# Six subtractions of the second mixer move from VectorE to GpSimd in a split-precision transformer kernel

**Trace summary.** How to read it: one execution, slowest core, us unless ns; L and a number is a source line. 1 busy time by engine, 2 the same in 40 slices (tenths; PEclk the granted TensorE clock), 3 DMA queues, 4 the chain that set the end, 5 groups by cost and what they waited for, 6 DMA issues and landing times.

```text
span 1118.6 us, 20482 instructions
## 1 busy us (share of the span) xinstructions
PE 1065.1 (95%) x8612; PEld 1036.1 (93%) x8612; DVE 733.0 (66%) x991; ACT 551.1 (49%) x663; POOL 55.9 (5%) x50
## 2 busy tenths in 40 slices
PE   3989999999999999999999999999599999999997
PEld 3989999999997899999999998988598999999997
DVE  5798666444567787676555668799856568445463
ACT  4856564443447455454444447894444226444341
POOL 3440000000000000000000000130000000000000
PEclk9999999999999999999999999999899999999999
DMA  9423346555763746556565536233000137655511
GB/s 298 156 76 113 114 151 226 177 177 178 295 186 113 222 155 207 171 151 226 165 196 180 181 104 207 76 128 100 1 1 1 39 116 252 193 179 174 180 71 38
DMA packets 119040, 167.17 MB, mean 149 GB/s; under 512 B 5825, under 2 KB 99649, under 8 KB 118593
## 3 DMA queue, kind: packets, MB, share of 16 engines
q1 hardware_dynamic: 117264, 165.85, 46.1%
q10 hardware_dynamic: 1712, 0.43, 0.2%
HBM read 165.23 MB, written 1.05 MB: 149 GB/s over the span
## 4 chain that ended last, share of the span: by engine, by line
PE 81%; DVE 13%; issue 3%; ACT 2%; POOL 1%; DMA 1%; DVEq 0%; SPq 0%; ACTq 0%; POOLq 0%
PE banks L1984 23%; PE banks L1986 23%; PE banks L1985 23%; DVE sb_w_low L1222 3%; PE banks L2498 1%; PE banks L2575 1%; DVE sb_arena L1845 1%; DVE sb_state L1842 1%; PE banks L2563 1%; DVE sb_arena L1269 1%; POOL sb_arena L593 1%; DMA sb_x<-in_x_t 1%; PE banks L2154 1%; PE banks L2378 1%; ACT sb_w_high L661 1%
## 5 line engine op out<-in xcount | busy, mean ns | idle before, releaser
L1222 DVE TENSOR_TENSOR sb_w_low<-sb_raw,sb_w_high 128x2048 fp32r<-128x2048 f32 x148 | 339.1, 2295 | 247.8 <-ACT sb_w_high L661 247.7
L1984 PE MATMUL banks<-sb_act_high,sb_w_low 128*128 128x256 f32 x1376 | 396.7, 288 | 20.8 <-DVE sb_w_low L1242 17.4
L661 ACT ACTIVATE sb_w_high<-sb_raw 128x2048 fp32r<-128x2048 f32 x148 | 281.9, 1911 | 269.0 <-PE banks L1986 268.9
L1986 PE MATMUL banks<-sb_act_high,sb_w_high 128*128 128x256 f32 x1376 | 390.7, 284 | 0.0
L1985 PE MATMUL banks<-sb_act_low,sb_w_high 128*128 128x256 f32 x1376 | 388.3, 282 | 0.0
L1984 PEld LDWEIGHTS banks<-sb_act_high,sb_w_low 128*128 128x128 f32 x1376 | 261.1, 190 | 24.8 <-issue 18.3
L1985 PEld LDWEIGHTS banks<-sb_act_low,sb_w_high 128*128 128x128 f32 x1376 | 263.0, 191 | 0.5 <-issue 0.2
L1986 PEld LDWEIGHTS banks<-sb_act_high,sb_w_high 128*128 128x128 f32 x1376 | 259.7, 189 | 0.0
L1984 PE MATMUL banks<-sb_hidden_high,sb_w_low 128*128 128x256 f32 x896 | 254.4, 284 | 0.6 <-DVE sb_hidden_low L1668 0.6
L1986 PE MATMUL banks<-sb_hidden_high,sb_w_high 128*128 128x256 f32 x896 | 253.4, 283 | 0.0
L1985 PE MATMUL banks<-sb_hidden_low,sb_w_high 128*128 128x256 f32 x896 | 251.2, 280 | 0.0
(11 more groups left out here) (353 smaller groups left out, 1138.3 us busy)
## 6 DMA issues: line engine op xcount, KB each, us to landing
sb_raw<-in_ffn_w SPq DMA_DIRECT2D x64, 1024.0 KB, 5.3
sb_raw<-in_w_up SPq DMA_DIRECT2D x16, 1024.0 KB, 5.4
sb_raw<-in_w_down SPq DMA_DIRECT2D x16, 1024.0 KB, 4.9
sb_raw<-in_sgu_w_in SPq DMA_DIRECT2D x16, 1024.0 KB, 5.4
sb_raw<-in_rwkv_w_rkv SPq DMA_DIRECT2D x12, 1024.0 KB, 5.4
sb_raw<-in_w_in SPq DMA_DIRECT2D x8, 1024.0 KB, 7.1
sb_raw<-in_sgu_w_out SPq DMA_DIRECT2D x8, 1024.0 KB, 4.9
sb_raw<-in_w_out SPq DMA_DIRECT2D x4, 1024.0 KB, 5.3
```

The lines of the kernel that those rows point to most:

```text
L661: nc.scalar.activation(whi[s][:], raw[s][:], ACT.Copy).then_inc(hi_done, 1)
L1222: nc.vector.tensor_tensor(wlo[s][:], raw[s][:], f32(whi[s][:]), ALU.subtract).then_inc(lo_done, 1)
L1984: nc.tensor.matmul(dst, l_lo, r_hi, start=start, stop=False, **kw)
L1986: return nc.tensor.matmul(dst, l_hi, r_hi, start=False, stop=stop, **kw)
```

**Old kernel.**

- median of 3 runs: 1120.24 us (1119.56 to 1121.36)
- the profiled execution, its own time: 1120.45 us
- its span in the trace: 1118.6 us, mean granted clock 0.992
- TensorE / VectorE / ScalarE / GpSimd busy: 95% / 66% / 49% / 5%
- low parts on VectorE, line 1222, whole kernel: 148 of 2.295 us mean
- the 31 multiplications of the loop, line 1842: 11.5 us
- the 31 additions of the loop, line 1845: 11.9 us
- chain of waits, 725 to 840 us: VectorE line 1222 / 1845 / 1842: 19.6% / 10.7% / 10.0%
- TensorE busy in the 28th of 40 slices (783 to 811 us, counting from 0): 5 tenths

**Task.**

```python
xs = h[None] + xx[None] * mu[:, None, None, :]
rkv = jnp.einsum('pbtd,pde->pbte', xs[:3], w_rkv)      # r, k, v: three 1024x1024 products
...
y = _wkv7_scan(r_h, heads(decay), k_h, v_h, kk, kk * heads(a))   # S = S*w + sa*kka + v*k, per token
...
return y @ w_o                                          # output weights, 1024x1024
```

**Modification.** The six low parts of value units 10 and 11 and of the four output units are taken out of the VectorE program. Three of them stood inside the loop of 31 steps, one behind the transposes, and two behind the first masking of the level matrices. They are formed by GpSimd, one behind the other, once GpSimd has finished line 641 and VectorE the low part of value unit 9. The waits of the other engines on the counters stay.

```diff
-    BASE_LOWS = {8: U_RKV + 10, 15: U_RKV + 11, 24: U_WO}
@@ GpSimd
             for k in range(KT):
                 pool.wait_ge(xs_done, 16 + k + 1)
                 pool.wait_ge(a_hi, A_RWKV + 24 + k + 1)
                 pool.tensor_tensor(act_lo[:, k, :], RW.XS[:, k, :], f32(act_hi[:, k, :]), ALU.subtract)\
                     .then_inc(a_lo, 1)
+
+            pool.wait_ge(lo_done, U_RKV + 10)
+            for u in range(U_RKV + 10, U_WO + 4):
+                pool.wait_ge(hi_done, u + 1)
+                pool.tensor_tensor(wlo[u % RING][:], raw[u % RING][:], f32(whi[u % RING][:]), ALU.subtract)\
+                    .then_inc(lo_done, 1)
@@ VectorE
             for j in range(NB - 1):
 
-                if j in BASE_LOWS:
-                    low(BASE_LOWS[j])
                 if j == 6:
                     take_receptance(3)
...
             nc.vector.transpose(RW.WTB, RW.WB).then_inc(base_done, 1)
-            low(U_WO + 1)
-            dve.wait_ge(lo_done, U_WO + 2)
...
             take_l(0)
             for q in range(4):
                 p = q - 1
                 if q == 0:
-                    low(U_WO + 2)
-                    low(U_WO + 3)
                     dve.wait_ge(lo_done, U_WO + 4)
                 masked(q, "AK", RW.AK[q % 2], "upper_strict")
```

**Outcome.** New time over old: 1.015, so slower.

| | before | after |
|---|---|---|
| median (4 runs each) | 1120.11 us (1119.56 to 1121.36) | 1136.98 us (1136.07 to 1138.36) |
| profiled execution, its own time / span | 1120.45 / 1118.6 us | 1136.07 / 1134.2 us |
| mean granted clock | 0.992 | 0.983 |

The ratio is 1.015, with a 95% interval of 1.0137 to 1.0163: the change makes the kernel about 17 us slower. The span grew by 15.6 us.

What follows compares the result with a forecast made beforehand. VectorE was taken to bound the kernel from about 745 to 799 us. About 26 us of standing less 9 us gained made some 17 us, taken as 15 us more: 1135 us, range 1122 to 1143 us.

Steps and rivals of the forecast that it cites:

- VectorE, not TensorE, bounds this stretch: From about 745 to 799 us VectorE bounds the kernel, through the loop of 31 steps, the transposes and the low parts.
- VectorE waits out the whole GpSimd instruction: In the loop, one VectorE instruction gets through per GpSimd one; beside line 641 a 60-element step took 0.66 us.
- The price of one: 4.6 us for 2048 columns, by size from 1024 columns: A GpSimd subtraction of 2048 elements takes about 4.6 us, estimated by size from 2.39 us for 1024.
- Six instructions, about six short VectorE instructions let through, about 26 us of standing still: Six GpSimd subtractions take 27.6 us, nearly all beside the loop, letting through about six 0.3 us steps: about 26 us standing.
- The gain: 6.9 us in the loop and 2 us behind it: Three low parts leaving the loop give 6.9 us; three between transposes and first masks, 6.6 us, are credited 2: 9 us.
- Seventeen less a part for low parts that fall into gaps of the loop or behind it: Loss of 26 less 9, some 17 us, reduced to 15 us for low parts in loop gaps or behind the loop.
- TensorE has slack for the value units that come late because the receptance copy is held up: The stall delays the loop's last receptance copy, TensorE's next value unit and later high and low parts; TensorE has slack.
- The other side, large instructions not excluding each other, at 1111 us: Strongest opposing case: no exclusion between VectorE and GpSimd, the 9 us gained whole, 1111 us; chance of faster 0.12.
- Engines that merely share, each at half speed, for 5 to 8 us more: Alternative for VectorE beside GpSimd: both slowed to half, time still rises some 5 to 8 us; no separate chance given.

**Why the prediction was right, and where a step was off.**

The main cause of the measured 17 us: the loop of 31 dependent steps on VectorE sets the end of this stretch, and while GpSimd runs a subtraction of 128x2048 elements, one VectorE instruction of the loop stands until it ends. Six subtractions of 4.61 us made VectorE stand for 25.3 us, and the six low parts taken from VectorE gave back only about 9 us. Six GpSimd instructions of the same length added to the unchanged kernel, which nothing in the mixer waits for, made it slower by 24.8 us. The changed kernel with its six subtractions cut to 16 columns was 9.0 us faster than the kernel before.

- *VectorE, not TensorE, bounds this stretch.* Right. The 25.3 us on VectorE came through almost whole to the end. TensorE had a new stop of 12 us in front of value unit 9, where it waited for a copy of receptance that VectorE makes inside the loop. With GpSimd started only behind this copy the stop was gone, and the kernel took 1138.25 us, no less.
- *VectorE waits out the whole GpSimd instruction.* Right. This was read from eight short GpSimd instructions beside which loop instructions of up to 87 columns took 0.63 to 0.68 us, where 112 columns took 0.28 us once GpSimd had finished. At the longer GpSimd instruction the same 112 columns took 4.54 us. The Trainium skill, page "SBUF — State Buffer", section "Who interferes with whom", says that a VectorE instruction with two SBUF inputs contends with a GpSimd instruction that reads SBUF, that the ports they share are an exclusive lock, and that the order of issue decides who blocks. The traces here agree: the stretched instructions of VectorE began 0.2 to 0.4 us behind a GpSimd instruction. That these ports are the cause was not tested apart; no run has a GpSimd instruction that reads nothing from SBUF.
- *The price of one: 4.6 us for 2048 columns, by size from 1024 columns.* Right, 4.607 us in the mean. The Trainium skill, page "GPSIMD Engine Reference", section "Elementwise — side-by-side cycle accounting", gives 4497 ns on GpSimd and 2293 ns on VectorE for a `tensor_tensor` addition of 2048 fp32 elements. The traces agree within a few per cent for the subtraction here: 2295 ns in the mean on VectorE, and 4.52 to 4.83 us on GpSimd, where the longest began while VectorE was busy.
- *Six instructions, about six short VectorE instructions let through, about 26 us of standing still.* Right: six, and 25.3 us. The six did not run back to back, as GpSimd waited for high parts between them; in the kernel where they did, VectorE stood for 25.6 us.
- *The gain: 6.9 us in the loop and 2 us behind it.* Right within 0.5 us in the sum. The three low parts that left the loop had held it for 6.6 us, since the next instruction starts 2.21 us after such a low part; behind it the gap to the first mask shrank by 2.75 us, of 6.6 us of VectorE work, since the spreading on ScalarE and the first products take the rest.
- *Seventeen less a part for low parts that fall into gaps of the loop or behind it.* The reason for these 2 us was wrong. The only gap in the loop was the receptance copy of 0.69 us, and none of the six fell behind the loop: the last ended at 800.5 us, the loop at 804.3 us. The time came out at 1136.98 us where 1135 us was forecast, and without the deduction the forecast would have been 1137 us. The standing was 25.3 us and not 26, and the gain 9.4 us (6.6 and 2.75) and not 9, so the measured terms add up to 16 us. That the deduction brought the forecast within 1 us of them is luck. The two profiled executions differ by 15.6 us, the medians by 16.9 us. Nearer than that executions of one kernel do not agree: seven of the kernel before lay between 1119.32 and 1121.9 us.
- *TensorE has slack for the value units that come late because the receptance copy is held up.* Right, by the same 1138.25 us with the copy ahead of all stalls: TensorE's waits of 12.0 and 14.0 us became one of 29.0 us, and the end did not move.
- *The other side, large instructions not excluding each other, at 1111 us.* It did not happen, but its size is about right: with GpSimd's work cut to 16 columns the kernel took 1112.43 us.
- *Engines that merely share, each at half speed, for 5 to 8 us more.* It did not happen either: in the kernel after, VectorE instructions took either their full wait or their usual time, 4.47 us and then 0.30 us for the same 135 columns.

**What to carry to other kernels.**

Idle time of GpSimd was not free beside VectorE work with two SBUF inputs. A GpSimd instruction of 4.6 us that read two tiles in SBUF cost VectorE 4.2 us of standing, and spared it 2.3 us, six times. This price was measured beside a chain of short dependent instructions. Beside one long VectorE instruction it was the other way about: the low part of 2048 columns that ran beside line 641 in the kernel before took 2.47 instead of 2.29 us, and GpSimd waited (below). Whether a move of this kind pays beside long VectorE work was not tested. Before work is moved between these two engines, look in the trace for a place where they already run together, and compare the length of one VectorE form inside it and just behind it. If GpSimd must be used there, short pieces cost less than long ones: with each subtraction cut into eight the kernel took 1131.05 instead of 1136.98 us, which gave back 6 of the 25 us of stalls.

**What the runs showed of the hardware that was not expected.**

- The delay per VectorE instruction beside GpSimd instructions of 256 columns was about 0.41 us, for 112 as for 256 columns (0.69 against 0.28 us, 0.84 against 0.42 us). Between these two lengths it did not depend on VectorE's own length.
- A VectorE instruction with one of its inputs in PSUM was not delayed. With each subtraction cut into eight pieces the receptance copy (512 columns, PSUM and SBUF in, SBUF out) took 0.69 us in the midst of the 48 pieces, as it did with GpSimd idle. The 128x1024 transpose ahead of the loop, with one SBUF input, took 1.23 us beside GpSimd's low parts of the mixed inputs, in the kernels before and after; a transpose of the same size took 1.20 us with GpSimd idle. The Trainium skill, page "SBUF — State Buffer", section "Who interferes with whom", states that a VectorE instruction with at most one SBUF input, outside its two-port modes, does not contend with GpSimd; the copy agrees, as far as one run shows it.
- The wait goes both ways. In the kernel before, seven of GpSimd's eight instructions of 256 columns (line 641) took about 0.74 us. The second began at 750.31 us, while VectorE formed a low part of 2048 columns (750.05 to 752.52 us), and took 2.79 us. The view of line 641 (shortest, median and longest in ns) and VectorE's row:

```profile
L641 POOL TENSOR_TENSOR sb_act_low<-sb_arena,sb_act_high x8: 733/740/2793, 749.6 to 756.5; 128x256 fp32r<-128x256 f32 x8
```

```profile
750.05 2.47 DVE L1222 TENSOR_TENSOR sb_w_low<-sb_raw,sb_w_high 128x2048 fp32r<-128x2048 f32 x1
```

- Behind short VectorE instructions GpSimd lost little in the kernel after: its fourth subtraction, which began 0.04 us behind a VectorE instruction of 0.41 us, took 4.83 us; the fifth and sixth, which began 0.22 and 0.12 us behind one of 0.39 and 0.34 us, took 4.60 and 4.57 us.
- While TensorE stood, its granted clock fell to half, and the first group behind the stop began there. In the kernel after it was 0.84 from 795 to 800 us and 0.50 from 800 to 810 us (1.2 GHz), with TensorE idle from about 795 to 809 us. The first 16 products took 3.46 us; the next such group, at the clock of 1.00 (2.4 GHz), took 1.98 us. In the kernel before the same group took 3.76 us behind its own stop, so this group is no part of the difference.
